# An S5 mixer's set-up: angles, decays, output maps and scalings between VectorE, ScalarE and GpSimd

### What is the reference?

```python
def s5_mixer(u, lambda_re, lambda_im, log_step, b_re, b_im, c_re, c_im, d_skip, w_glu):
    lam = lax.complex(jnp.minimum(lambda_re, -1e-4), lambda_im)      # 64 groups x 64 states
    step = jnp.exp(log_step)[:, None]
    lam_bar = jnp.exp(lam * step)
    b_bar = ((lam_bar - 1.0) / lam)[:, :, None] * lax.complex(b_re, b_im)
    c = lax.complex(c_re, c_im)
    ug = u.reshape(bsz, seq_len, 64, 16)
    bu = jnp.einsum('blgh,gph->blgp', ug, b_bar)
    _, states = lax.associative_scan(_ssm_combine, (a, bu), axis=1)  # x[t] = lam_bar x[t-1] + bu[t]
    y = jnp.einsum('blgp,ghp->blgh', states, c).real + d_skip * u
    val, gate = jnp.split(jax.nn.gelu(y) @ w_glu, 2, axis=-1)
    return val * jax.nn.sigmoid(gate)

def reference(x, ...):                                    # SEQ 512, 16 meta tokens, D 1024, FFN 2816
    h = concatenate([meta, x])
    # layer 0
    h = h + s5_mixer(rms_norm(h, s5_norm), ...)
    h = h + conv_ffn(rms_norm(h, ffn_norm[0]), ...)        # up, causal conv of 3, silu(gate) * val, down
    # layer 1
    k, v = shared_kv(h)
    h = h + window_sink_attention(rms_norm(h, attn_norm), k, v, w_q, sinks, w_o)
    h = h + conv_ffn(rms_norm(h, ffn_norm[1]), ...)
    return rms_norm(h, final_norm)[:, 16:]
```

### Which lines change?

GpSimd now makes the chunk angles (in four passes in place of VectorE's three), the sum plane `c0[0]` (TensorE and ScalarE made it before), `rhot`, the output maps of blocks 0 and 1, the padded maps `bpad`, and the scaling of the last three quarters of `u5`, on a semaphore `u_late`. ScalarE squares all four quarters first, each into a buffer of its own, loads the table of Sqrt ahead of its phase copies, and goes from the phases and one copy of `lam3` to `map_copy`. VectorE's reduction for `rstd` comes behind four products. The loads of `h` and of all weights wait until the inputs and `par_s5` have landed. `gated` in the gated product uses the engine's chain in place of a semaphore of its own.

```diff
--- before.py
+++ after.py
@@ -237,7 +237,7 @@
     NQR = 4
     QG = G // NQR
     z = Zone(Z_CPOW, NCP * 3 * PB * TH)
-    usq = [z.put(f"usq{n}", QG * NCOL) for n in range(2)]
+    usq = [z.put(f"usq{n}", QG * NCOL) for n in range(NQR)]
     cg = [zrot, zscan]
     half_sum = [t[:, 0:PAIRS * HC].rearrange("p (q h) -> p q h", q=PAIRS) for t in ysb]
 
@@ -325,7 +325,7 @@
         c0_ready, bbar_ready, bpad_ready, bpad_zero, skip_ready = (
             sem(n) for n in ("c0_ready", "bbar_ready", "bpad_ready", "bpad_zero", "skip_ready"))
         v_read = sem("v_read")
-        map_ready, c0_full, lam_parts = sem("map_ready"), sem("c0_full"), sem("lam_parts")
+        map_ready, turn_ready, lam_parts, u_late = (sem(n) for n in ("map_ready", "turn_ready", "lam_parts", "u_late"))
         map_full, map_copied, v_full, z_ready = (
             sem(n) for n in ("map_full", "map_copied", "v_full", "z_ready"))
         cpow_ready, kern_full, kern_ready = (sem(n) for n in ("cpow_ready", "kern_full", "kern_ready"))
@@ -338,8 +338,8 @@
         hi_done, lo_done, slab_used = (sem(n) for n in ("hi_done", "lo_done", "slab_used"))
         dn_added, big_used = sem("dn_added"), sem("big_used")
         low_out, gate_sum, value_sum, dn_half = sem("low_out"), sem("gate_sum"), sem("value_sum"), sem("dn_half")
-        glu_sig, glu_mul, glu_done, sq0_done, xn_done, xu_hi, xu_lo, stat0_full, stat0_read, rinv0 = (
-            sem(n) for n in ("glu_sig", "glu_mul", "glu_done", "sq0_done", "xn_done", "xu_hi", "xu_lo", "stat0_full",
+        glu_sig, glu_done, sq0_done, xn_done, xu_hi, xu_lo, stat0_full, stat0_read, rinv0 = (
+            sem(n) for n in ("glu_sig", "glu_done", "sq0_done", "xn_done", "xu_hi", "xu_lo", "stat0_full",
                              "stat0_read", "rinv0"))
         tap_done, tap1_added, conv_done, silu_done, act_done, act_hi, act_lo = (
             sem(n) for n in ("tap_done", "tap1_added", "conv_done", "silu_done", "act_done", "act_hi", "act_lo"))
@@ -422,7 +422,6 @@
 
         LAM_PS = (NB - 3) * 3 * PB * T
         lam_ps = ps[:, 5, 0:LAM_PS].rearrange("p (m k) -> p m k", k=T)
-        c0_ps = ps[:, 4, :].rearrange("p (b q h) -> p b q h", b=NB, q=PB)
 
         def powers(b, parts, first):
 
@@ -488,6 +487,8 @@
             for n in range(NQR):
                 dma(u5[:, n * QG:(n + 1) * QG, :], uraw[:, n * QG:(n + 1) * QG, :]).then_inc(u_in[n], 16)
             dma(keep[:, :], par_keep).then_inc(keep_in, 16)
+            sp.wait_ge(u_in[NQR - 1], 16)
+            sp.wait_ge(s5p_in, 16)
             dma(h[:, :, :], h0).then_inc(h_in, 16)
 
             def load(s):
@@ -565,9 +566,7 @@
             def squares(n):
 
                 eng.wait_ge(u_in[n], 16)
-                if n >= 2:
-                    eng.wait_ge(ssq_full, n - 1)
-                run(usq[n % 2][:, :], u5[:, n * QG:(n + 1) * QG, :].rearrange("p g c -> p (g c)"), ACT.Square
+                run(usq[n][:, :], u5[:, n * QG:(n + 1) * QG, :].rearrange("p g c -> p (g c)"), ACT.Square
                     ).then_inc(usq_ready, 1)
 
             eng.wait_ge(angles_ready, 1)
@@ -576,43 +575,31 @@
             chain.link(run(pm["c"][:, :], pm["c"][:, :], ACT.Square))
             run(pm["c"][:, :], pm["c"][:, :], ACT.Copy, scale=-2.0, bias=1.0).then_inc(sincos_ready, 1)
 
-            squares(0)
+            for n in range(NQR):
+                squares(n)
             eng.wait_ge(s5p_in, 16)
             run(c0[:, :, 2], by_block(s5p[:, 3]), ACT.Copy)
             run(c0[:, :, 1], by_block(s5p[:, 4]), ACT.Copy, scale=-1.0).then_inc(c0_ready, 1)
-            squares(1)
-            squares(2)
-            eng.wait_ge(lpow_ready, 1)
-            run(lam3[:, :, 0], in_blocks(lpow[0]), ACT.Copy).then_inc(lpow_ready, 1)
-            squares(3)
 
             eng.wait_ge(args_ready, 1)
             run(after(1), after(2), ACT.Sin, scale=-TURN)
             chain.link(run(after(0), after(2), ACT.Sin, scale=0.5 * TURN))
             chain.link(run(after(0), after(0), ACT.Square))
+            eng.wait_ge(lpow_ready, 1)
+            run(lam3[:, :, 0], in_blocks(lpow[0]), ACT.Copy).then_inc(lpow_ready, 1)
             chain.link(run(after(0), after(0), ACT.Copy, scale=-2.0, bias=1.0))
-            eng.wait_ge(ssq_read, 1)
             eng.wait_ge(memset_done, 1)
-            run(rstd[:, :], rstd[:, :], ACT.Sqrt, scale=1.0 / D, bias=eps[:, :]).then_inc(rstd_ready, 1)
-            run(before(0), after(0), ACT.Copy)
+            run(pm["s"][:, 0:1], eps[:, :], ACT.Sqrt)
             run(before(1), after(1), ACT.Copy, scale=-1.0)
             run(before(2), after(1), ACT.Copy)
-            run(after(2), after(1), ACT.Copy, scale=-1.0).then_inc(phase_ready, 1)
-            eng.wait_ge(c0_full, 1)
-            run(c0[:, :, 0], c0_ps, ACT.Copy).then_inc(c0_ready, 1)
+            run(after(2), after(1), ACT.Copy, scale=-1.0)
+            eng.wait_ge(ssq_read, 1)
+            run(rstd[:, :], rstd[:, :], ACT.Sqrt, scale=1.0 / D, bias=eps[:, :]).then_inc(rstd_ready, 1)
+            run(before(0), after(0), ACT.Copy).then_inc(phase_ready, 1)
             eng.wait_ge(lam_parts, 1)
             eng.wait_ge(lpow_ready, 2)
-            run(lam_ps, lam3[:, 2:NB - 1, :, :, 0:T].rearrange("p b n q k -> p (b n q) k"), ACT.Copy)
-            run(rhot[:, :, 1:NV - 1], rho[:, :, None].to_broadcast([P, PAIRS, NV - 2]), ACT.Copy
+            run(lam_ps, lam3[:, 2:NB - 1, :, :, 0:T].rearrange("p b n q k -> p (b n q) k"), ACT.Copy
                 ).then_inc(rhot_ready, 1)
-
-            eng.wait_ge(bpad_zero, 1)
-            eng.wait_ge(bbar_ready, 1)
-            for g2 in range(2):
-                part = slice(g2 * S, (g2 + 1) * S)
-                ins = run(bpad[part, :, :, :, g2, :].rearrange("p b n q h -> p (b n q) h"),
-                          bbar[part].rearrange("p b n q h -> p (b n q) h"), ACT.Copy)
-            ins.then_inc(bpad_ready, 1)
 
             def map_copy(b, parts):
 
@@ -869,14 +856,9 @@
             for n in range(NQR):
                 pe.wait_ge(usq_ready, n + 1)
                 for i in range(QG // 4):
-                    ins = mm(ssq_ps, blockones, usq[n % 2][:, i * 4 * NCOL:(i + 1) * 4 * NCOL],
+                    ins = mm(ssq_ps, blockones, usq[n][:, i * 4 * NCOL:(i + 1) * 4 * NCOL],
                              start=n == 0 and i == 0, stop=n == NQR - 1 and i == QG // 4 - 1)
                 ins.then_inc(ssq_full, 1)
-            pe.wait_ge(c0_ready, 1)
-            for n in (1, 2):
-                ins = mm(ps[:, 4, :], ident, c0[:, :, n].rearrange("p b q h -> p b (q h)"), start=n == 1, stop=n == 2)
-            ins.then_inc(c0_full, 1)
-
             def input_map(b, parts):
 
                 if parts[0] == 0:
@@ -893,7 +875,11 @@
 
             def additions(b):
                 pe.wait_ge(map_copied, 3 * b + 3)
-                pe.wait_ge(u_ready, (b * 8 + 7) // QG + 1)
+                quarter = (b * 8 + 7) // QG
+                if quarter == 0:
+                    pe.wait_ge(u_ready, 1)
+                else:
+                    pe.wait_ge(u_late, quarter)
                 if b >= 1:
                     pe.wait_ge(v_read, b)
                 for q in range(PB):
@@ -907,7 +893,7 @@
 
             def kernels(b):
                 pe.wait_ge(skip_ready, 1)
-                pe.wait_ge(bpad_ready, 1)
+                pe.wait_ge(bpad_ready, 2)
                 pe.wait_ge(cpow_ready, b + 1)
                 if b >= 1:
                     pe.wait_ge(kern_ready, b)
@@ -1333,7 +1319,7 @@
                 stt(a["a"], a["n"], -part, a["a"], ALU.mult, ALU.add)
                 link(stt(turn8, a["m"], -part / 8, turn8, ALU.mult, ALU.add))
             ts(a["a"], a["a"], -PI_IN, PI_IN, ALU.max, ALU.min).then_inc(angles_ready, 1)
-            ts(turn8, turn8, float(1 / (2 * np.pi)), None, ALU.mult)
+            ts(turn8, turn8, float(1 / (2 * np.pi)), None, ALU.mult).then_inc(turn_ready, 1)
             exp_small(dve, link, a["mag"], a["ar"], [a[n] for n in "vnfq"], pm_int[:, :])
             tt(rho[:, :], a["mag"], a["mag"], ALU.mult)
             tt(a["d"], a["lr"], a["lr"], ALU.mult)
@@ -1364,23 +1350,18 @@
             tt(lam3[:, :, 1], in_blocks(lpow[1]), in_blocks(lpow[0]), ALU.subtract)
             stt(lam3[:, :, 2], in_blocks(lpow[1]), -1.0, in_blocks(lpow[0]), ALU.mult, ALU.subtract).then_inc(lam_parts, 1)
 
-            dve.wait_ge(const_in, 16)
-            link(tt(turns, turn8[:, :, None].to_broadcast([P, PAIRS, MID]),
-                    chunk8[:, None, :].to_broadcast([P, PAIRS, MID]), ALU.mult))
-            link(ts(after(1), turns, MAGIC, None, ALU.add))
-            stt(after(2), after(1), MAGIC, turns, ALU.subtract, ALU.subtract).then_inc(args_ready, 1)
             dve.wait_ge(s5p_in, 16)
             cgv = [t[:, 0:PAIRS * HC].rearrange("p (q h) -> p q h", q=PAIRS) for t in cg]
             for r in range(2):
                 ins = tt(cgv[r], a[f"coef{r}"][:, :, None].to_broadcast([P, PAIRS, HC]), s5p[:, 0], ALU.mult)
             link(ins)
```

(66 more changed lines are left out.)

### What did one profiled run look like?

How to read it: one execution, slowest core, us unless ns; L and a number is a source line. 1 busy time by engine, 2 the same in 40 slices (tenths; PEclk the granted TensorE clock), 3 DMA queues, 4 the chain that set the end, 5 groups by cost and what they waited for, 6 DMA issues and landing times.

```text
span 467.5 us, 10478 instructions; the slowest of 8 cores (461.5 to 467.5 us)
## 1 busy us (share of the span) xinstructions
PE 415.9 (89%) x4209; PEld 329.3 (70%) x4209; DVE 319.9 (68%) x699; ACT 244.5 (52%) x480; POOL 23.6 (5%) x25
## 2 busy tenths in 40 slices
PE   0925787899999799999999999999987989999995
PEld 0614776778998699999999999999474434444531
DVE  6997886778877699999999967666058213333421
ACT  2495321258666488877888755664036124333320
POOL 2002252300000000000000000000000000000000
PEclk9965998999999799999999999999995999999999
DMA  8910474446997159889797797767909999999300
GB/s 223 331 37 1 97 114 80 80 91 185 308 322 219 42 166 325 225 299 286 244 313 239 239 303 223 237 219 238 326 19 309 318 341 321 331 339 341 141 0 24
DMA packets 30684, 99.32 MB, mean 212 GB/s; under 512 B 3563, under 2 KB 13101, under 8 KB 25261
## 3 DMA queue, kind: packets, MB, share of 16 engines
q1 hardware_dynamic: 29117, 96.07, 66.7%
q10 hardware_dynamic: 1520, 2.58, 1.8%
HBM read 97.40 MB, written 1.25 MB: 211 GB/s over the span
## 4 chain that ended last, share of the span: by engine, by line
PE 84%; ACT 6%; DVE 6%; issue 2%; DMA 1%; ACTq 0%
PE ps L992 29%; PE ps L993 14%; PE ps L1060 12%; PE ps L1068 6%; PE ps L903 4%; PE ps L1256 4%; PE ps L890 3%; PE ps L945 2%; PE ps L917 1%; ACT win L623 1%; PE ps L1075 1%; PE ps L939 1%; PE ps L1031 1%; PE ps L1145 1%; PE ps L1157 1%
## 5 line engine op out<-in xcount | busy, mean ns | idle before, releaser
L1464 DVE TENSOR_TENSOR w_lo<-raw,w_hi 128x1024 fp32r<-128x1024 f32 (+1 forms) x88 | 105.1, 1198 | 24.4 <-ACT w_hi L666 23.9
L992 PE MATMUL ps<-xu,w_hi 128*128 128x424 f32 x352 | 109.7, 375 | 3.4 <-DVE xu L1513 3.4
L666 ACT ACTIVATE w_hi<-raw 128x1024 fp32r<-128x1024 f32 (+1 forms) x88 | 90.9, 1036 | 28.0 <-PE ps L993 27.5
L993 PE MATMUL ps<-xu,w_lo 128*128 128x212 f32 x352 | 92.5, 263 | 0.0
L992 PEld LDWEIGHTS ps<-xu,w_hi 128*128 128x128 f32 x352 | 67.6, 192 | 5.6 <-issue 3.7
L993 PEld LDWEIGHTS ps<-xu,w_lo 128*128 128x128 f32 x352 | 68.5, 194 | 0.0
L992 PE MATMUL ps<-act,w_hi 128*128 128x420 f32 x176 | 53.2, 368 | 0.0
L993 PE MATMUL ps<-act,w_lo 128*128 128x210 f32 x176 | 45.5, 259 | 0.0
L992 PE MATMUL ps<-xg,w_hi 128*128 128x432 f32 x128 | 39.7, 373 | 0.0
L993 PEld LDWEIGHTS ps<-act,w_lo 128*128 128x128 f32 x176 | 33.6, 191 | 0.0
L992 PEld LDWEIGHTS ps<-act,w_hi 128*128 128x128 f32 x176 | 33.0, 188 | 0.5
(11 more groups left out here) (314 smaller groups left out, 690.9 us busy)
## 6 DMA issues: line engine op xcount, KB each, us to landing
raw<-w_up SPq DMA_DIRECT2D x44, 512.0 KB, 5.5
raw<-w_glu SPq DMA_DIRECT2D x16, 512.0 KB, 11.8
raw<-w_dn SPq DMA_DIRECT2D x16, 448.0 KB, 4.8
big_act<-w_up SPq DMA_DIRECT2D x7, 1024.0 KB, 12.9
big<-w_up SPq DMA_DIRECT2D x6, 1024.0 KB, 19.7
big_raw<-w_up SPq DMA_DIRECT2D x5, 1024.0 KB, 14.4
big<-w_dn SPq DMA_DIRECT2D x5, 1024.0 KB, 15.8
toep<-kern_scratch SPq DMA_DIRECT2D x64, 64.0 KB, 3.0
```

What stands on the lines that cost most here:

```text
L666: run(w_hi[:, s % NSPL, 0:n], raw_of(s), ACT.Copy).then_inc(hi_done, 1)
L992: mm(acc_of(a, 2 * n), hi, x[:, k, :, :].rearrange("p e n -> p (e n)"), start=start, stop=False)
L993: return mm(acc_of(a, n), lo, x[:, k, 0, 0:n], start=False, stop=stop)
L1464: tt(w_lo[:, s % NSPL, n], raw_of(s)[:, n], f32(w_hi[:, s % NSPL, n]), ALU.subtract).then_inc(lo_done, 1)
```

### How fast was the old version?

| | before |
|---|---|
| median of 2 runs | 478.24 us (468.44 to 488.04) |
| profiled execution | 469.32 us |
| its span, slowest core (core 5) | 467.5 us; the 8 cores 461.5 to 467.5 |
| granted TensorE clock, 8 cores | 0.956 to 0.972 |
| busy share PE, DVE, ACT, POOL | 89%, 68%, 52%, 5% |
| first `map_copy` (L623) starts | 39.16 us |
| first `additions` (L903) | 43.57 to 47.41 us |
| first split of weights, mixer ended | 104.9 us |

### What was predicted before the run?

It took the chain through VectorE and ScalarE, for which TensorE waits ahead of the mixer's first block, as the bound. Sum: 468.4 - 8.7 (earlier additions) + 0.4 (GpSimd slips) = 460.1 us, range 456 to 466.

### Faster or slower?

Run time went up by 1.5%.

The kernel became slower. On one chip the changed kernel takes 474.87 us (median of 11 runs) and the kernel before 468.34 us (median of 10); the ratio is 1.0146, 95% interval 1.0116 to 1.0177, so some 6.8 us more. The forecast was 460.1 us. Runs in which the cores of one die ran at a visibly lower clock than the others are left out of all ratios, on both sides.

The account below looks back on a forecast made before the run.

Parts of the forecast that it names:

- VectorE's products start near 20.2 and the first input map ends near 28.3: Ahead of block 0: angle passes and two output maps off VectorE move s5p products from 23.33, first input map from 31.4.
- Four angle passes end near 18: Set-up on GpSimd: angles start at about 9.6 us, each pass over 1056 columns costs about 2, so four end near 18.
- ScalarE's line ends near 29.6, before the transposes deliver: Ahead of block 0: ScalarE's last copies end near 29.6, transposes deliver at 30.3; first map copy starts then, not at 39.16.
- A shift ahead of block 0 passes on to the end: TensorE is 92 to 100% busy from 104.9 us, so time won before block 0 should reach the kernel's end.
- Inside the mixer each step of 7 us holds GpSimd's 3.1 plus at most 2.2: Mixer: GpSimd's work per 7 us step, 3.1 plus at most 2.2 us, fits within the step.
- The way to the other side that it named: GpSimd's strided copies and one-input passes cost twice the estimate; args, bpad, scalings some 8 us late: about 470 us, no gain.
- its own plan: GpSimd ahead of block 0: c, skip, rhot, two output maps and bpad done by 34 to 37, late scaling by 39.
- The loads that wait: The delayed h and w_glu loads are not needed before 104.9 us.
- the forecast 8.3 us: Whole kernel: 8.7 us gained ahead of block 0, 0.4 taken off for GpSimd slips, from 468.4 to 460.1 us.

### Why was the prediction wrong?

**The main cause.** GpSimd's new work runs at the same time as VectorE's and holds VectorE's operations on SBUF up, and VectorE was what this stretch waited for. The last product of `bbar`, the tile from which the input maps are made, ended at 39.46 us in place of 29.55. Of these 9.9 us, the powers of lambda and the two `lam` passes behind them account for 8.5 (the products with `s5p` began at 28.68, where VectorE's freed program would have allowed 20.2), the products for 4.6 (10.8 us from the first to the last, 6.2 before); the 3.2 us of angle passes taken off VectorE are to be set against them. On the mean of the eight cores the first additions ended 5.1 us later and the mixer 6.4 us later. Shown directly: four passes of GpSimd that nobody reads, put into the kernel before, made VectorE's powers 5.45 us late and the kernel 5.1 us slower (ratio 1.0101, 1.0069 to 1.0134). With the angle passes and the first two output maps back on VectorE, the changed kernel was at 1.0029 (1.0005 to 1.0053) of the kernel before, where the whole change is at 1.0146 (1.0116 to 1.0177); either one back alone gave 1.0076 and 1.0069. These ratios are from two chips.

**A second place.** The same collision stands inside the mixer. There GpSimd scales the last two quarters of the inputs beside VectorE's work on the states: in the changed kernel an addition of 0.72 us took 2.4 to 2.6 and a scan of 1.32 took 3.5, on every core. It fits what block 0 doesn't explain. With the angle passes and both output maps back on VectorE the first additions ended 1.9 us earlier than in the trace of the kernel before (taken on another chip), yet the mixer ended 0.3 us later; with either one back alone they ended 0.5 and 0.2 us later, and the mixer 2.4 and 2.8. From the end of the first additions the mixer took 56.8 to 57.6 us in these three kernels, and 54.3 on the same chip where GpSimd had the four unused passes and no scaling. On a core of the run with both back TensorE waited 2.73 us for VectorE behind such a scan. In the changed kernel the mixer behind its first additions took 56.2 us in place of 54.9. That the late scalings make all of this difference is not shown: with GpSimd's long set-up passes cut short and the late scalings whole, the operations were stretched alike and this stretch took 54.9 us.

**What blocks what.** In the traces a VectorE operation that is held up by one of GpSimd's two-input products, copies or memsets isn't slowed in proportion: it waits for that one's end, and then takes its own time. A product of 32 columns, 0.18 us alone, took 2.42 us, to the end of GpSimd's 2.44 us pass. The SBUF page of the Trainium skill ("SBUF — State Buffer", section "Who interferes with whom") describes an exclusive lock held for the whole instruction, and says that VectorE's operations with two SBUF inputs collide with a GpSimd operation that reads SBUF, and those in a two-port mode, `tensor_scalar` among them, with any. The traces agree with it in three things: beside memsets, which read nothing, VectorE's TENSOR_SCALARs waited (2.70 us for 0.18) and its two-input operations did not; beside a two-input pass of GpSimd both kinds waited (1.86 and 2.42 us for 0.18); and an input map with `lam` in PSUM kept its 1.76 us beside a GpSimd scaling, where one with `lam` in SBUF took 3.02, having waited for the end of a GpSimd copy. Beside GpSimd's one-input passes (2.95 us each) they do not agree with it, and there the measurement decides: the first stall in each pass ended some 1.15 us after the pass had begun (12.19 + 0.94 beside 11.97), and behind it six operations with two SBUF inputs (1.32 us together, as before) and two TENSOR_SCALARs (0.18 and 0.23) ran inside the first of these passes. Why stays open.

**The steps of the prediction, one by one.**

- "VectorE's products start near 20.2 and the first input map ends near 28.3": this failed, and with it the forecast. They started at 28.68, and the map ended at 41.26. The sum took VectorE's durations from a trace in which GpSimd did next to nothing between its first memset and 41.85 us, and kept them while it laid some 25 us of GpSimd work beside them. The overlap was priced at nothing. The trace before held a warning: GpSimd's last output map took 4.54 us in place of 3.09, and VectorE's addition beside it 1.45 in place of 0.72.
- "Four angle passes end near 18": they ended at 20.49. The two one-input passes took 2.95 us each, not 2. For ScalarE of small weight: it stood waiting for VectorE's reduction until 37.18 us afterwards.
- "ScalarE's line ends near 29.6, before the transposes deliver": right in the order, not in the time. Its last copy ended at 38.99, because VectorE's reduction for `rstd` came so late, and still ahead of the transposes. ScalarE waited 5.08 us for that reduction and then 4.33 for the transposes; in the kernel before, TensorE had waited 6.4 us for ScalarE. This is why `bbar` was 9.9 us later but the first map copy only 4.2 and the first additions 5.0.
- "A shift ahead of block 0 passes on to the end": right in kind, with an addition. On the mean of the cores the first additions ended 5.1 us later, the mixer 6.4, the span was 7.2 longer, and the measured time 6.8. With the four unused passes these were 5.4 and 4.8, and 5.1 in time. When GpSimd's long passes were cut short, the first additions and the mixer ended 6.2 us earlier, and the time fell by 4.8. But where 1.9 us had been won ahead of block 0, with both pieces of work back on VectorE, none of it arrived.
- "Inside the mixer each step of 7 us holds GpSimd's 3.1 plus at most 2.2": GpSimd had the room, and the scalings took 2.5 to 3.0 us. The step counted GpSimd's time only, and again not what they do to VectorE beside them (a scan of 3.5 us for 1.32).
- The way to the other side that it named, GpSimd so slow that its results come late, was the wrong one. GpSimd was late by its own plan (bpad ended at 45.05 and not by 37, the first late scaling at 49.02 and not 39), but bpad was there ahead of its use at 52.39, and TensorE never waited for it; the unused passes cost 5 us with no result to wait for.
- The loads that wait did no harm that could be seen: with them kept and only the two pieces of GpSimd's work moved back, the first additions ended earlier than in the kernel before and the ratio was 1.003. They were not run alone. That the new order without collisions would gain the forecast 8.3 us is not shown either: with the passes cut short the gain was 4.8 us, stalls from the rest of GpSimd's work included.

### What carries over to other kernels?

Work moved to GpSimd is not free because GpSimd is idle: price it by what VectorE does beside it. If VectorE is what the stretch waits for, every short VectorE operation with two SBUF inputs, or of the TENSOR_SCALAR kind, can be stretched to the end of the GpSimd instruction that it meets; chains of small dependent operations suffer most, 0.18 us ones having taken 2.4. The rows suggest, and no run here tests, giving GpSimd's passes a time when VectorE waits for another engine or reads PSUM. Keep them short, look in the trace of before for pairs that overlap already, and follow the work to its last pass: two of the moved scalings collided only 10 to 20 us after block 0 had begun. When two profiles are of different slowest cores, compare the means of all cores.

### What did the runs show of the hardware?

- A write-only GpSimd operation costs VectorE as much as a reading one where VectorE's chain has TENSOR_SCALARs: four memsets of 2.7 us made the powers 7.8 us late, four reading passes of 10.3 us together 5.45.
- The blocking goes both ways. Six GpSimd products took 8.75 us beside VectorE's products where three alone take 3.09, and the late scaling of 1088 columns took 3.88 us beside an input map and 2.49 later on.
- On GpSimd a one-input TENSOR_SCALAR over 1056 columns (2.95 us, and 2.93 with a dense output in the kernel with unused passes) took longer than a two-input product (2.01 us); over 33 columns it was 0.35 against 0.24. A copy of a broadcast over 2080 columns took 2.37. All of these ran beside VectorE's work, so waits of GpSimd may be in them: the same copy took 4.22 us with the output maps back on VectorE.
